# Folding the mLSTM memory, pairing the score products and reordering the opening of a two-layer decoder kernel

## The chip, the cores and the metric

The kernel runs on all 8 cores of one Trainium2 chip. Each core computes 64 token rows of the final output, and no core talks to another. The metric is the device time of the slowest core, in microseconds; the median of several runs is quoted.

## The reference

Two layers act on x (512 tokens, 1024 channels) with a condition vector c:

```
mod = silu(c) @ ada_w[layer] + ada_b[layer];  shift, scale, gate = split(mod, 3)
h   = rms_norm(x, ln_g) * (1 + scale) + shift
x   = x + gate * mixer(h)
```

The mixer of layer 0 multiplies h by one input matrix of 3072 columns. Its parts are the queries, keys, values and gate path (aq, ak, av, az) of 8 attention heads of width 64, and the input and gate path (bx, bz) of 4 mLSTM heads of width 128. For the mLSTM, bx passes a causal convolution of four taps and a SiLU, which gives xc. Then q = xc·wq, k = xc·wk, v = bx·wv with block-diagonal matrices, and per head

```
w[t,s] = (q_t . k_s) * exp(decay terms);   num_t = sum_s w[t,s] v_s;   den_t = sum_s w[t,s]
h_t = layer_norm(num_t / max(|den_t|, exp(-m_t)))
```

The mixer of layer 1 is a gated spatial unit with an input matrix of 3072 columns. Each mixer ends in an output matrix.

## The kernel before

All work of a core is written out by one list of jobs, `plan()` (L74 to L112). Every engine walks this list in its order and runs those jobs for which it has a function (`walk` at the end of each engine's block). So the list sets the order on TensorE (PE), ScalarE (ACT), VectorE (DVE), GpSimd (POOL) and on the DMA queue of SyncE (SP). An engine stands still at a wait until it is met, and all of its later jobs stand behind it.

**Weights.** They arrive in blocks of 1 MB in a ring of five slots, `raw`, in the order of `STREAM`, which is taken from the same list. SP issues block n only when block n-5 has been used up (L366 to L379). A "split" block is a half (512 of 1024 rows) of 512 columns of a weight matrix. ACT rounds it to `w_hi`, DVE subtracts to make `w_lo`, and PE multiplies three times, hi by hi, hi by lo and lo by hi (`gemm`, L581). `w_hi` and `w_lo` have three slots, so a split waits until PE has used the one three before it. An "ada" block belongs to the shift, scale and gate sums and is multiplied as it is by silu(c) (`ada_sums`, L780): eight products of 32 columns each in four column tiles of the array, after which ACT copies the sums to `ada_row` and PE turns them to columns (`mod_cols`, L544) or to a broadcast row (`gate_row`, L551). The last stretch uses "plain" blocks without a split (L607).

**The opening.** For layer 0 the shift and scale sums come in quarters (job "pre": two blocks, shift and scale, of 256 columns, L527). "premod" turns them to columns (L536), and DVE makes `mod` and `gain` (L1112 to L1117). "xn" multiplies a slice k of x by the reciprocal norm on DVE (L1101); "h" makes `h_hi` on ACT (L859), the exact h on DVE (L1145) and `h_lo` (L1080). One "xn" or "h" job covers two of the eight slices k. "gpart" (w, a) runs the 24 products of half w of the bx weights with the two slices 4w+2a and 4w+2a+1, so each gpart needs one quarter of the sums. The order in the list is:

```
pre 0 | premod 0 | fold | pre 1 | gpart 0,0 | premod 1 | pre 2 | premod 2 | gpart 0,1 | pre 3 | premod 3 | gpart 1,0 | gpart 1,1
```

**The mLSTM.** PE makes values for all tokens ("mv", L621, four small products for each of four token blocks), keys for all tokens ("mk", L628, one product of 512 columns per head) and queries of the core's own block ("mq", L633). "mst" makes the scores, "mpv" the weighted sums, "mstat" and "mnorm" (DVE, L1284 to L1305) the layer norm, and "hbt" turns the result (PE, L706).

**The attention.** For each head, "s" multiplies queries padded with zeros to 128 rows by the keys (L735) and adds a mask (L736); DVE takes the maximum, ACT the exponential, DVE normalizes ("p"), and PE turns it ("ptr").

Of the kernel before, what the change touches and what calls it, by code (L numbers as in the profile page):

```python
# [16 lines left out]
F32 = mybir.dt.float32  # L17
# [44 lines left out]
QC = D // 4  # L62
ADA = [(0, 2, 0), (0, 2, 1), (1, 0, 0), (1, 1, 0), (1, 0, 1), (1, 1, 1), (1, 2, 0), (1, 2, 1)]
# [10 lines left out]
def plan():  # L74


    s = [("stats",), ("rstd",), ("pre", 0, 0), ("pre", 0, 1), ("premod", 0), ("xn", 0, 2), ("h", 0, 2), ("part", 0, 0), ("fold",),
         ("xn", 2, 4), ("part", 0, 1), ("pre", 1, 0), ("pre", 1, 1), ("gpart", 0, 0), ("premod", 1), ("h", 2, 4), ("xn", 4, 6),
         ("pre", 2, 0), ("pre", 2, 1), ("premod", 2), ("gpart", 0, 1), ("part", 1, 0), ("h", 4, 6), ("xn", 6, 8), ("part", 1, 1),
         ("pre", 3, 0), ("pre", 3, 1), ("premod", 3), ("gpart", 1, 0), ("h", 6, 8), ("split", 2), ("gpart", 1, 1), ("split", 3),  # L80
# [6 lines left out]
    s += [("gemm", 7, 0), ("gate", 0), ("mv", 0), ("mv", 1), ("gates",), ("ada", 2), ("gemm", 7, 1), ("gtok",), ("mv", 2),  # L87
          ("mv", 3), ("lf",),
          ("gemm", 7, 2), ("cum",), ("mk", 0), ("mk", 1), ("gemm", 7, 3), ("arow",), ("mk", 2), ("mk", 3), ("gate", 1), ("mq",),
          ("early", 20), ("split", 10)]  # L90

    s += [("gemm", 8, 0), ("split", 11), ("gemm", 9, 0), ("knorm",), ("ada", 3), ("mcol",), ("gemm", 10, 0), ("qt",),
          ("bzt",), ("azt",), ("gemm", 10, 1), ("kt", 0), ("kt", 1), ("kt", 2), ("kt", 3), ("mb",), ("mod", 2), ("gemm", 10, 2)]
    s += [("s", 0), ("s", 1), ("mst", 0), ("p", 0), ("mst", 1), ("p", 1), ("ada", 4), ("gemm", 10, 3), ("split", 12),
          ("mst", 2), ("ptr", 0),
          ("s", 2), ("mst", 3), ("ptr", 1), ("s", 3), ("p", 2), ("split", 13), ("gemm", 11, 0)]
    s += [("mpv", 0), ("mpv", 1), ("ptr", 2), ("s", 4), ("p", 3), ("mpv", 2), ("mpv", 3), ("ptr", 3), ("mod", 3), ("ada", 5),
          ("s", 5), ("p", 4),
          ("gemm", 11, 1), ("mstat",), ("ptr", 4), ("s", 6), ("p", 5), ("gemm", 11, 2), ("mnorm",), ("ptr", 5), ("s", 7), ("p", 6),
          ("hbt",),  # L100
          ("mod", 4), ("gemm", 11, 3), ("p", 7), ("y", 4, 8), ("ptr", 6), ("pv", 0), ("pv", 1), ("ptr", 7), ("split", 14),
          ("y", 0, 2),
          ("gemm", 12, 0), ("pv", 2), ("pv", 3), ("early", 21), ("y", 2, 4), ("mod", 5), ("split", 15), ("gemm", 13, 0),
# [15 lines left out]
for _job in SCHED:  # L119
    if _job[0] == "pre":  # L120
        STREAM.append(_job)
    elif _job[0] == "ada":
        STREAM += [(*_job, 0), (*_job, 1)]
# [7 lines left out]
def products():  # L131

    one = {"stats": "dve", "fold": "dve", "pre": "act", "premod": "dve", "mod": "dve", "gate": "dve", "mk": "act", "mq": "act",
# [21 lines left out]
    return made  # L155

# [11 lines left out]
def build(nc, x_t, x_own, weights, ada_first, ada, cols_in, gate_b, ln_gb, spatial_t, out):  # L168
    with ExitStack() as ctx:
# [39 lines left out]
        c_pad = sb("c_pad", [P, KT, 32])  # L209
# [33 lines left out]
        mk, vatt = mk_v, mk_v  # L243
# [13 lines left out]
        qt = flat_wbd[:, 512:1536].rearrange("p (h q) -> p h q", h=AH)  # L257
# [14 lines left out]
        def col(name, n=0, k=1):  # L272
# [11 lines left out]
        part_done = sem("part_done")  # L284
# [7 lines left out]
        h_hi_ready, h_exact, h_ready = sem("h_hi_ready"), sem("h_exact"), sem("h_ready")  # L292
# [5 lines left out]
        sq_summed, qk_var, qk_ln, qk_ready, qt_zero = (sem("sq_summed"), sem("qk_var"), sem("qk_ln"), sem("qk_ready"),  # L298
                                                       sem("qt_zero"))
# [59 lines left out]
        def _(sp):  # L359
            for a in range(2):  # L360
                sp.dma_start(act[:, KH * a:KH * a + KH, :], x_t[:, KH * a:KH * a + KH, :]).then_inc(x_in[a], 16)
            for n, (kind, m, kh) in enumerate(STREAM):
                if n >= RAW:
# [3 lines left out]
                    if last[0] == "pre":  # L367
                        sp.wait_ge(psum_ready, READY[last])
                    elif last[0] == "ada":
                        sp.wait_ge(psum_ready, READY[last[0:2]])  # L370
# [15 lines left out]
        def _(pool):  # L386
            count = [0]

            def link(ins):
# [8 lines left out]
                               pattern=[[-1, P]], channel_multiplier=1).then_inc(consts, 1)  # L398

# [7 lines left out]
            for name, dst in (("wqkv_t", wbd_t), ("wqkv", wbd)):  # L407
                small = col(name, 0, 48).rearrange("p (m h o) -> p m h o", m=3, h=MH)
                for m in range(3):
                    for h in range(MH):  # L410
                        last = pool.tensor_tensor(dst[:, m, h, :].rearrange("p (b o) -> p b o", o=4),
                                                  small[:, m, h:h + 1, :].to_broadcast((P, 32, 4)),
                                                  block_diag.rearrange("p (b o) -> p b o", o=4), ALU.mult)
# [1085 lines left out]
```

## Time and profile before

| what | value |
|---|---|
| runs | 250.52, 250.63, 252.71 us (median 250.63) |
| the profiled execution | 252.31 us, its span 250.6 us on the slowest core |
| spans of the 8 cores | 246.6 to 250.6 us |
| PE, DVE, ACT, POOL busy | 91%, 55%, 46%, 14% of the span |
| bytes read from HBM | 63.66 MB |

The span is the time from the first to the last instruction of the slowest core, which here is core 3. Busy time of PE is that of its matmuls, which are pipelined and whose ends are modelled, so that one matmul's record overlaps the next by about 0.15 us. An fp32 product leaves two records, a transpose or a product of rounded halves one.

### The profile page before, as it was taken

The numbers are of one execution on the slowest core, as the hardware profiler recorded it, in microseconds if no ns is written. First come the engines' busy times: TensorE is split into PE (matmuls) and PEld (weight loads), VectorE is DVE, ScalarE is ACT, GpSimd is POOL, SyncE is SP. The second block draws the span as 40 slices with busy tenths as digits, with TensorE's granted clock in tenths as the row PEclk, the third lists the DMA queues.
The fourth block names the chain that finished last, engine by engine and source line by source line (L and its number), as shares of the span: only waits on it lengthen the run. The fifth ranks groups of instructions, "written<-read, shape, count | busy, mean of one in ns | idle before, by whom it ended". The sixth has DMA issues, their size and how long they took to land.

```text
span 250.6 us, 3394 instructions; the slowest of 8 cores (246.6 to 250.6 us)
## 1 busy us (share of the span) xinstructions
PE 226.9 (91%) x1257; PEld 152.1 (61%) x1257; DVE 137.5 (55%) x274; ACT 115.6 (46%) x197; POOL 36.0 (14%) x67
## 2 busy tenths in 40 slices
PE   0397899899999899999999999999999599999893
PEld 0136486588676684967687678677785178634230
DVE  0338807865779981319821686488769649221202
ACT  2544305381653492656558536252655556323100
POOL 4698020200000000001001000000005600061000
PEclk9998589999999999999999999999999769888887
DMA  6999999999699999932994096690269899999921
GB/s 213 289 319 349 348 279 252 354 358 314 166 335 331 335 333 335 337 118 52 307 303 177 3 260 243 212 313 24 86 238 296 239 318 304 302 350 345 348 111 42
DMA packets 9408, 64.13 MB, mean 256 GB/s; under 512 B 1072, under 2 KB 1200, under 8 KB 1968
## 3 DMA queue, kind: packets, MB, share of 16 engines
q1 hardware_dynamic: 8064, 57.94, 70.6%
q10 hardware_dynamic: 720, 3.89, 4.8%
q0 software_dynamic: 608, 2.10, 2.9%
q8 instruction: 10, 0.16, 0.2%
q14 instruction: 6, 0.05, 0.1%
HBM read 63.66 MB, written 0.26 MB: 255 GB/s over the span
## 4 chain that ended last, share of the span: by engine, by line
PE 69%; DMA 17%; DVE 7%; ACT 4%; issue 1%; SPq 0%; ACTq 0%; DVEq 0%
PE bank L581 32%; PE bank L607 10%; DMA raw<-ada 7%; DMA raw<-ada_first 7%; PE bank L780 4%; DMA cols<-cols_in 3%; PE bank L706 3%; PE bank L735 3%; PE bank L504 3%; DVE w_lo L1080 2%; PE bank L751 2%; PE bank L761 1%; PE bank L621 1%; PE bank L698 1%; PE bank L688 1%
## 5 line engine op out<-in xcount | busy, mean ns | idle before, releaser
L581 PE MATMUL bank<-w_hi,h_hi 128*128 128x512 f32 x120 | 49.5, 413 | 0.0
L1080 DVE TENSOR_TENSOR w_lo<-raw,w_hi 128x1024 fp32r<-128x1024 f32 x38 | 44.6, 1219 | 8.5 <-ACT w_hi L826 8.5
L581 PE MATMUL bank<-w_lo,h_hi 128*128 128x512 f32 x120 | 47.3, 394 | 0.0
L581 PE MATMUL bank<-w_hi,h_lo 128*128 128x512 f32 x120 | 47.2, 394 | 0.0
L826 ACT ACTIVATE w_hi<-raw 128x1024 fp32r<-128x1024 f32 x40 | 39.9, 1049 | 8.8 <-PE bank L581 7.4
L581 PEld LDWEIGHTS bank<-w_hi,h_hi 128*128 128x128 f32 x120 | 22.8, 190 | 9.9 <-issue 5.6
L581 PEld LDWEIGHTS bank<-w_lo,h_hi 128*128 128x128 f32 x120 | 22.8, 190 | 5.1
L581 PEld LDWEIGHTS bank<-w_hi,h_lo 128*128 128x128 f32 x120 | 22.8, 190 | 4.6 <-issue 0.2
L607 PE MATMUL bank<-raw,bx_kt 128*64 128x512 f32 x72 | 19.7, 700 | 0.7 <-ACT bx_kt L826 0.7
L780 PE MATMUL bank<-raw,c_pad 128*32 128x512 f32 x128 | 16.6, 627 | 3.6 <-DMA raw<-ada 3.6
L504 PE MATMUL bank<-at_h_hi,ones 128*128 128x512 f32 x8 | 6.7, 1023 | 10.4 <-DVE at_h_hi L1090 10.4
L826 ACT ACTIVATE ada_row<-bank 128x256 f32<-128x256 f32 (+1 forms) x16 | 7.6, 483 | 18.3 <-PE bank L780 12.1
L581 PE MATMUL bank<-h_hi,w_hi 128*128 128x512 f32 x32 | 13.7, 428 | 0.0
L607 PEld LDWEIGHTS bank<-raw,bx_kt 128*64 128x64 f32 x72 | 6.2, 157 | 12.2 <-issue 11.2
L581 PE MATMUL bank<-h_hi,w_lo 128*128 128x512 f32 x32 | 13.2, 412 | 0.0
L581 PE MATMUL bank<-h_lo,w_hi 128*128 128x512 f32 x32 | 13.2, 412 | 0.0
L859 ACT ACTIVATE h_hi<-act,mod,gain 128x512 fp32r<-128x512 f32 x8 | 6.1, 809 | 15.2 <-DVE gain L1117 11.6
L527 PE MATMUL bank<-raw,c_pad 128*32 128x256 f32 x128 | 10.1, 446 | 3.2 <-DMA raw<-ada_first 3.1
L1172 DVE TENSOR_REDUCE qs<-pt_a 128x8 f32<-128x512 f32 x5 | 3.4, 684 | 14.3 <-ACT pt_a L893 14.3
L504 PEld LDWEIGHTS bank<-at_h_hi,ones 128*128 128x128 f32 x8 | 2.4, 318 | 13.6 <-issue 12.2
L981 ACT ACTIVATE act<-bank,mx,qs 128x512 f32<-128x512 f32 x8 | 6.2, 779 | 9.6 <-DVE mx L1336 9.6
L1335 DVE TENSOR_REDUCE mx<-bank 128x1 f32<-128x512 f32 x8 | 5.5, 691 | 9.2 <-PE bank L736 9.2
(245 smaller groups left out, 341.6 us busy)
## 6 DMA issues: line engine op xcount, KB each, us to landing
raw<-weights SPq DMA_DIRECT2D x29, 1024.0 KB, 10.7
raw<-ada SPq DMA_DIRECT2D x16, 1024.0 KB, 9.1
raw<-ada_first SPq DMA_DIRECT2D x8, 1024.0 KB, 15.8
act<-x_t SPq DMA_DIRECT2D x2, 1024.0 KB, 8.5
act<-weights ACTq DMA_DIRECT2D x1, 1024.0 KB, 5.9
vals_probs<-weights ACTq DMA_DIRECT2D x1, 1024.0 KB, 8.6
act<-ln_gb POOLq DMA_DIRECT2D x2, 512.0 KB, 16.7
pt_a<-weights ACTq DMA_DIRECT2D x1, 1024.0 KB, 13.9
```

What stands on the lines that cost most here:

```text
L504: last = pe.matmul(b[:, :], ones[:, :], sq[:, 2 * n, :], start=n == 0, stop=n == KT // 2 - 1)
L527: last = pe.matmul(b[32 * j:32 * j + 32, 0:QC], c_pad[:, k, :], block[:, k, :], start=k < 4, stop=k >= 4, tile_position=(0, 32 * j))
L581: last = pe.matmul(b[:, :], lhs, rhs, start=first and i == 0 and n == 0, stop=final and i == KH - 1 and n == 2)
L607: last = pe.matmul(b[OWN_T * side:OWN_T * side + OWN_T, :], left[:, place[0], place[1]], block[:, 2 * kk + side, :], start=IS_FIRST[w] and ...
L706: last = pe.transpose(b[:, P * q:P * q + P], src(q), ident[:, :])
L735: pe.matmul(b[:, :], qt[:, h, :], kt[:, h // 2, :], start=True, stop=False)
L780: last = pe.matmul(b[32 * j:32 * j + 32, :], c_pad[:, KH * kh + j, :], raw[:, s, j, :], start=kh == 0, stop=kh == 1, tile_position=(0, 32 ...
L826: return nc.scalar.activation(dst, src, ACT.Copy)
L859: nc.scalar.activation(h_hi[:, k, :], act[:, k, :], ACT.Identity, bias=mod[:, 0, k:k + 1], scale=gain[:, 0, k:k + 1]).then_inc(h_hi_ready, 1)
L981: nc.scalar.activation(probs[:, h % 3, :], bank(("s", h))[:, :], ACT.Exp, bias=mx[:, 1, h:h + 1], scale=qs[:, 3, 32 + h:33 + h], accum_out ...
L1080: return v_e.tensor_tensor(dst, whole, hi.bitcast(F32), ALU.subtract)
L1335: link(v_e.reduce_max(mx[:, 0, h:h + 1], b[:, :], AX_X))
```

## The change

**The memory is folded.** Keys are no longer made: the queries are multiplied by wq and then by the transpose of wk ("mq", then the new "mqk"), and the scores are taken against xc itself. Values are not made either: "mv" now only turns bx, the weighted sums are taken over bx, and two new jobs turn the four sums ("mnt") and multiply them by wv ("mnv"). "mstat" then follows "mnv".

**The score products are paired.** Queries are no longer padded. The two heads of a pair are multiplied at once, each in its own half of the rows of the array.

**Shift and scale sums share a bank.** `c_pad` has 33 columns, so that a window of 32 of them puts silu(c) in row 0 or in row 1. The blocks of shift and scale accumulate into one bank, one ACT copy takes both, and a product with two columns turns both. This holds for the quarters and for the layer-1 pairs (2,3) and (4,5), whose four blocks now come together in the stream.

**The opening.** PE starts with 16 products of ones by ones. The order is now:

```
warm | pre 0 | premod 0 | fold | gpart 0,0 | pre 1 | premod 1 | gpart 0,1 | pre 2 | premod 2 | gpart 1,0 | pre 3 | premod 3 | gpart 1,1
```

ACT copies the sums of quarter 0 before it takes the reciprocal norm. The gain is multiplied into x together with the reciprocal norm, `h_hi` then adds the shift alone, and `h_lo` is one instruction.

**The rest.** Layer 1's input is turned by transposes instead of products; POOL writes its block-diagonal constants in 5 instructions instead of 24 and no longer zeroes `qt`; the early load of weight block 20 moves from behind "mq" to behind the last "mst"; the jobs of the softmax stretch are put in another order.

```diff
+    s = [("warm",), ("stats",), ("pre", 0), ("premod", 0), ("rstd",), ("xn", 0, 2), ("part", 0, 0), ("h", 0, 2), ("fold",),
+         ("part", 0, 1), ("gpart", 0, 0), ("pre", 1), ("premod", 1), ("xn", 2, 4), ("h", 2, 4),
+         ("gpart", 0, 1), ("pre", 2), ("premod", 2), ("part", 1, 0), ("xn", 4, 6), ("h", 4, 6), ("part", 1, 1),
+         ("gpart", 1, 0), ("pre", 3), ("premod", 3), ("xn", 6, 8), ("h", 6, 8), ("split", 2), ("split", 3), ("gpart", 1, 1),
+         ("split", 4)]
...
+    s += [("gemm", 7, 0), ("gate", 0), ("gate", 1), ("mv", 0), ("mv", 1), ("gates",), ("ada", 2), ("gemm", 7, 1), ("gtok",), ("mv", 2),
+          ("mv", 3), ("lf",),
+          ("gemm", 7, 2), ("cum",), ("mq",), ("gemm", 7, 3), ("arow",), ("mqk",), ("split", 10)]
...
+    s += [("s", 0), ("s", 1), ("mst", 0), ("p", 0), ("mst", 1), ("p", 1), ("ada", 4), ("gemm", 10, 3), ("split", 12),
+          ("ptr", 0), ("ptr", 1), ("s", 2), ("s", 3), ("mst", 2), ("p", 2), ("mst", 3), ("p", 3), ("early", 20), ("split", 13), ("gemm", 11, 0)]
+    s += [("mpv", 0), ("mpv", 1), ("ptr", 2), ("ptr", 3), ("s", 4), ("s", 5), ("mpv", 2), ("p", 4), ("mpv", 3), ("p", 5),
+          ("gemm", 11, 1), ("mnt",), ("ptr", 4), ("ptr", 5), ("mnv",), ("mstat",), ("s", 6), ("s", 7), ("p", 6), ("gemm", 11, 2), ("mnorm",), ("p", 7),
           ("hbt",),
+          ("mod", 4), ("gemm", 11, 3), ("y", 4, 8), ("ptr", 6), ("pv", 0), ("pv", 1), ("ptr", 7), ("split", 14),
...
+            def c_at(k, row):
+                return c_pad[:, k, 1 - row:33 - row]
...
+            def warm():
+                b = fresh(pe, ("stats",))
+                pe.wait_ge(consts, 1)
+                for _ in range(WARM):
+                    pe.matmul(b[:, 0:P], ones[:, :], ones[:, :], start=True, stop=True)
...
+                for which in range(2):
+                    s = landed(pe, ("pre", q, which))
...
+                        last = pe.matmul(b[32 * j:32 * j + 32, 0:QC], c_at(k, which), block[:, k, :],
+                                         start=which == 0 and k < 4, stop=which == 1 and k >= 4, tile_position=(0, 32 * j))
...
+                    last = pe.transpose(b[:, P * h:P * h + P], bx[:, h, 3 + P * t:3 + P * t + P], ident[:, :])
...
+            def m_queries_keys():
+                b = fresh(pe, ("mqk",))
+                after_emptied(pe, ("mq",))
+                for h in range(MH):
+                    last = pe.matmul(b[:, P * h:P * h + P], wbd[:, 1, h, :], mq[:, h, :], start=True, stop=True)
...
+            def sums_values():
+                b = fresh(pe, ("mnv",))
+                after_emptied(pe, ("mnt",))
+                for h in range(MH):
+                    last = pe.matmul(b[:, P * h:P * h + P], mq[:, h, :], wbd[:, 2, h, :], start=True, stop=True)
...
+                for e in range(2):
+                    b = fresh(pe, ("s", h + e))
+                    r = slice(DA * e, DA * e + DA)
+                    pe.matmul(b[:, :], qt[r, h // 2, :], kt[r, h // 2, :], start=True, stop=False,
+                              tile_position=(DA * e, 0))
+                for e in range(2):
+                    pe.matmul(bank(("s", h + e))[:, :], ident_bf[:, :], mask_bf[:, :, :].rearrange("p s q -> p (s q)"),
+                              start=False, stop=True).then_inc(psum_ready, 1)
...
             def x_norm(k0, k1):
+                dve.wait_ge(mod_ready, k0 // 2 + 1)
                 for k in range(k0, k1):
-                    v_e.tensor_tensor(act[:, k, :], act[:, k, :], rstd, ALU.mult).then_inc(xn_ready, 1)
+                    v_e.scalar_tensor_tensor(out=act[:, k, :], in0=act[:, k, :], scalar=gain[:, 0, k:k + 1], in1=rstd,
+                                             op0=ALU.mult, op1=ALU.mult).then_inc(xn_ready, 1)
...
+                    v_e.scalar_tensor_tensor(out=h_lo[:, k, :], in0=act[:, k, :], scalar=mod[:, 0, k:k + 1],
+                                             in1=h_hi[:, k, :].bitcast(F32), op0=ALU.add, op1=ALU.subtract).then_inc(h_ready, 1)
```

## Rows read from the trace of the kernel before

**Rows 1.** The page, part 4: who holds the chain that ended last.

```profile
PE 69%; DMA 17%; DVE 7%; ACT 4%; issue 1%; SPq 0%; ACTq 0%; DVEq 0%
```

**Rows 2.** Stretches: length; busy PE, PEld, DVE, ACT, POOL; clock, DMA share, GB/s.

```profile
124.00:192.20 68.20, 67.53 (x433) 52.53 (x433) 42.52 (x108) 36.34 (x78) 2.57 (x3) 1.00 0.60 195
192.20:205.00 12.80, 9.90 (x54) 4.59 (x53) 7.97 (x15) 5.80 (x14) 5.91 (x5) 0.73 0.90 277
```

**Rows 3.** PE in order of time, opening: start, length, what, records, idle before.

```profile
17.10 2.27 PE L527 MATMUL bank<-raw,c_pad 128*32 128x256 f32 x32
...
24.45 1.94 PE L527 MATMUL bank<-raw,c_pad 128*32 128x256 f32 x16 [1.16 <-DMA raw<-ada_first]
...
29.35 0.79 PE L581 MATMUL bank<-h_hi,w_hi 128*128 128x512 f32 x1
...
36.95 0.95 PE L536 MATMUL bank<-ones,ada_row 128*128 128x1 f32 x8
37.82 1.93 PE L527 MATMUL bank<-raw,c_pad 128*32 128x256 f32 x32
...
41.31 0.47 PE L581 MATMUL bank<-h_hi,w_hi 128*128 128x512 f32 x1
...
48.85 1.07 PE L527 MATMUL bank<-raw,c_pad 128*32 128x256 f32 x16 [0.81 <-DMA raw<-ada_first]
...
50.88 0.47 PE L581 MATMUL bank<-h_hi,w_hi 128*128 128x512 f32 x1
```

**Rows 4.** The chain of waits in order of time: start, length, what, records.

```profile
51.02 16.48 PE bank L581 x72
...
82.16 1.06 PE bank L780 x8
...
92.47 1.78 PE bank L621 x16
...
106.60 1.81 PE bank L628 x4
...
129.94 1.75 PE bank L706 x16
...
136.23 0.86 PE bank L735 x2
137.30 0.86 PE bank L735 x2
...
140.16 1.85 PE bank L780 x16
...
199.99 3.71 PE bank L761 x16
```

**Rows 5.** ACT in order of time, opening.

```profile
17.94 0.63 ACT L830 ACTIVATE pt_a<-pt_a 128x512 f32<-128x512 f32 x1 [3.25 <-DVE pt_a L1093]
...
38.39 1.52 ACT L859 ACTIVATE h_hi<-act,mod,gain 128x512 fp32r<-128x512 f32 x2 [8.52 <-DVE gain L1117]
39.81 0.36 ACT L826 ACTIVATE ada_row<-bank 128x256 f32<-128x256 f32 x1
```

**Rows 6.** DVE in order of time, opening.

```profile
21.50 0.69 DVE L1077 SCALAR_TENSOR_TENSOR pt_a<-pt_a 128x512 f32<-128x512 f32 x1
...
38.19 0.16 DVE L1117 TENSOR_TENSOR gain<-gain,cols 128x2 f32<-128x2 f32 x1
```

**Rows 7.** The page, part 5: the group of all `w_lo` instructions.

```profile
L1080 DVE TENSOR_TENSOR w_lo<-raw,w_hi 128x1024 fp32r<-128x1024 f32 x38 | 44.6, 1219 | 8.5 <-ACT w_hi L826 8.5
```

**Rows 8.** DVE in order of time, around the mLSTM's norm.

```profile
163.41 0.87 DVE L1284 BATCH_NORM_STATS2 st<-num 128x6 f32<-128x128 f32 x4
...
165.72 0.17 DVE L1297 TENSOR_SCALAR gt<-gt 128x4 f32<-128x4 f32 x1
...
168.47 1.11 DVE L1305 TENSOR_SCALAR num<-num,mv,gt 128x128 f32<-128x128 f32 x4
```

**Rows 9.** PE in order of time, the turning of the mLSTM's output.

```profile
170.37 0.60 PE L706 MATMUL bank<-ident,num 128*128 128x128 f32 x4
```

More of the change, by code:

```diff
@@ L131, in products @@
 def products():
-    one = {"stats": "dve", "fold": "dve", "pre": "act", "premod": "dve", "mod": "dve", "gate": "dve", "mk": "act", "mq": "act",
+    one = {"stats": "dve", "fold": "dve", "pre": "act", "premod": "dve", "mod": "dve", "gate": "dve", "mq": "act", "mqk": "act", "mnt": "act", "mnv": "act",
            "mv": "act", "gates": "act", "gtok": "dve", "cum": "dve", "arow": "dve", "mcol": "dve", "mb": "act",
@@ L155, in products, with row_of @@
     return made
+USED = {0: ("premod", 2), 1: ("premod", 3), 2: ("gate", 1), 4: ("gate", 0), 6: ("mod", 4), 7: ("mod", 2)}
+def row_of(n):
+    return n // 2 % 2 if n in PAIRS else n % 2
 PRODUCTS = products()
@@ L398, in _ @@
                                pattern=[[-1, P]], channel_multiplier=1).then_inc(consts, 1)
+            link(pool.memset(gate_sel[:], 0.0))
+            for g in range(4):
+                last = pool.affine_select(out=gate_sel[:], in_=gate_sel[:], compare_op=ALU.not_equal, fill=1.0,
+                                          base=-32 * g, pattern=[[-1, 8]], channel_multiplier=1)
+                if g < 3:
+                    link(last)
+            last.then_inc(sel_ready, 1)
             link(pool.memset(block_diag, 1.0))
@@ L760, in h1_turned @@
                 for q in range(4):
-                    last = pe.matmul(b[:, P * q:P * q + P], xn1[:, CH * half + P * q:CH * half + P * q + P],
-                                     col("turn", 0, P), start=True, stop=True)
+                    last = pe.transpose(b[:, P * q:P * q + P], xn1[:, CH * half + P * q:CH * half + P * q + P],
+                                        col("turn", 0, P))
                 last.then_inc(psum_ready, 1)
@@ L776, in ada_sums @@
                 b = fresh(pe, ("ada", n))
-                for kh in range(2):
-                    s = landed(pe, ("ada", n, kh))
-                    for j in range(KH):
-                        last = pe.matmul(b[32 * j:32 * j + 32, :], c_pad[:, KH * kh + j, :], raw[:, s, j, :],
-                                         start=kh == 0, stop=kh == 1, tile_position=(0, 32 * j))
+                rows = 1 + (n in PAIRS)
+                for row in range(rows):
+                    for kh in range(2):
+                        s = landed(pe, ("ada", n + row, kh))
+                        for j in range(KH):
+                            last = pe.matmul(b[32 * j:32 * j + 32, :], c_at(KH * kh + j, row), raw[:, s, j, :],
+                                             start=row == 0 and kh == 0, stop=row == rows - 1 and kh == 1,
+                                             tile_position=(0, 32 * j))
+                    if row < rows - 1:
+                        last.then_inc(ada_block, 1)
                 last.then_inc(psum_ready, 1)
```

228 lines of the change are left out of this document (97 added, 131 removed).

## The prediction

> **What bounds the kernel now.** I read the page's chain first. The reader is to see that TensorE (PE) holds 69% of it and DMA 17% [rows 1]: most of the time goes where PE works without a pause, and a smaller part where a block of weights is late. The stretches then tell where. From 124.0 to 192.2 us PE is busy for 67.5 of 68.2 us at the full clock while DMA is at 0.60 of its share [rows 2], so there every microsecond of PE work taken out moves the end, and transfers have room. PE in order of time shows how far forward this holds: until 48.85 it still stands ahead of blocks of the opening sums, and from 50.88 on the bx products run on, 72 of them in 16.48 us [rows 3, 4]. So there are two accounts: when the bx products end, and how much PE work and waiting lies behind them. The last stretch hangs on the blocks which the end of the middle sets free, and I let it move along with it.
>
> **Step 1, the opening: the chain of quarters.** Before, the sums of the next quarter were always multiplied ahead of the bx products of this one, so that the work of DVE and ACT on a quarter lay beside PE work. In the new order PE does gpart, then the sums of the next quarter, then needs exactly that quarter for the next gpart. PE works in order, so nothing covers the way between. Each of the three joints costs: the 32 records of a quarter's sums 1.93 us [rows 3]; ACT's copy 0.36 [rows 5]; the turn, which has half the products of the row with 0.95, 0.5 [rows 3]; `mod` and `gain`, from PE's end at 37.90 to 38.35, 0.45 [rows 3, 6]; xn as a product with two factors, as long as the same instruction at 21.50, 0.69 [rows 6]; `h_hi`, half of 1.52, 0.76 [rows 5]; `h_lo` as one instruction 0.69 [rows 6]; seven handovers at about 0.05. That is 5.7 us. In the second joint DVE also has a `w_lo` of 1.22 [rows 7] ahead of xn, so 6.9. Together 18.3.
>
> The start: the sums of quarter 0 end at 17.10 + 2.27 = 19.37 as before, since the second block lands then. ACT now copies them first (0.4) and then begins the reciprocal norm, so the warm products and faster statistics ahead of it gain nothing. From ACT's logarithm at 17.94 to DVE's last refinement, which ended at 22.19, 4.25 passed [rows 5, 6]. So 24.0, then two xn (1.4), `w_lo` (1.2) and `h_lo` (0.7): the first bx product at 27.3 instead of 29.35 [rows 3]. The first gpart took 36.95 - 29.35 = 7.6, partly at the low clock; the others take a third of 16.48, 5.5 [rows 3, 4]. The end of bx is then 27.3 + 7.6 + 3 x 5.5 + 18.3 = 69.7 us, against 50.88 + 11.0 = 61.9 before. **Term 1: +7.8.**
>
> **Step 2, the clock.** The same 16 records took 1.94 us at 24.45, behind a stretch of small products and waits, and 1.07 at 48.85: the 1.2 and the 2.4 GHz level [rows 3]. Around the waits from 192.2 to 205.0 the mean clock fell to 0.73 [rows 2]. A joint leaves PE 3.2 us without products but for the short turn, the second 4.4. No joint like it stands in the trace; the nearest rows are these two. Bounds: no fall (0), or all three joints, at what the first gpart took more than the others (2.1 each), 6.3. Falls depend on the moment, and the slowest of eight cores is measured; I take the middle between one and two. **Term 2: +3.1.**
>
> **Step 3, PE work behind bx.** "mv": two products in 1.78 become two sets of four transposes, 1.75 / 4 = 0.44 each; over both pairs 1.8 us less. "mk": two in 1.81, both pairs gone, 3.6 less [rows 4]. "mqk" and "mnv" have the form of half of that 1.78, and "mnt" is a set of transposes: 0.9 + 0.9 + 0.4 = 2.2 more. Two of four "mod" turns fall away at about 0.8 (the 0.95 of the same form less its overlap [rows 3]): 1.6 less. Scores: a head takes 137.30 - 136.23 = 1.07, of which 0.86 is the product and 0.21 the mask; a pair of heads whose products run at once takes 0.86 + 0.42 = 1.3 instead of 2.14; four pairs save 3.4 [rows 4]. Bounds: 0 if the two go one after the other, 3.4 if at once; I take 3.4, since the nearest row, the column tiles, does eight products of the same length in 1.85 [rows 4]. **Term 3: -8.2.**
>
> On the transposes, row and rule differ. The row has 16 in 1.75 us, 0.11 each, half of an fp32 product of the same size. The Trainium skill (TensorE: Matmul & The Clock Gate, Part 4) puts a 128x128 transpose at about 275 ns in a kernel. By that the 20 new ones behind bx would cost 3.3 us more, an estimate from that page, and the whole would come out 3 us slower; the row is this kernel's own, and it decides.
>
> **Step 4, a wait that is new.** "mstat" now stands behind "mnt" and "mnv", two PE jobs with two ACT copies, while "hbt" comes sooner after it. Behind "mnv": ACT's copy about 0.7 (as `h_hi`), the statistics on DVE from 163.41 to 165.89, 2.5 [rows 8]; then, in the list's order on DVE, two maxima of heads 6 and 7 and the normalization of 6, about 0.85 + 0.85 + 0.6; then four small steps of 0.2 and the row with 1.11 [rows 8]. Sum 7.4. PE has in that time one score pair, 1.3, and 12 products, 2.75: 4.05. Before, "hbt" ran at 170.37 with no wait [rows 9]. Queued behind the waiting "hbt" are "mod 4", 12 more products and the values, so the whole of PE. Bounds 0 and 4.5. **Term 4: +3.3.**
>
> **Step 5, transfers.** The order of the first ten blocks is kept, but those of quarter 2 are freed after gpart 0,1 and of quarter 3 after gpart 1,1's start, some 7 us later; SP is in order, so splits 2 to 5 and the first ada blocks land later by about what PE is late, and I count that at nothing beyond term 1. Blocks (3,0) and (3,1) now stand ahead of splits 10 and 11 and are needed at once: at the 277 GB/s of rows 2 a block takes 3.8 us. Against that goes the wait ahead of 82.16 [rows 4], which a later PE no longer has. Zero, with -0.7 and +3.8 as ends. ACT's load of block 20 now waits for the last "mst"; behind it stand a split and copies, but "mst" is over by then, and the DMA share of 0.60 has room for it. The POOL constants, `qt`, the smaller copies and the order of ptr, s and p lie beside PE work: nothing, and up to 0.5 without that cover. The blocks for the gate bias are issued some 5 us sooner by POOL and then compete with quarter 2, which is needed 7 us later than before.
>
> **Step 6, the tail.** The turning of layer 1's input takes 3.71 us at 199.99, in the stretch with clock 0.73 [rows 2, 4]. As transposes at the low level it takes about 1.8, at the high level the saving is 0.9. **Term 5: -1.9.**
>
> **Sum:** +7.8 +3.1 -8.2 +3.3 -1.9 = +4.1 us. The profiled execution took 252.31 us (span 250.6 and 1.7 around it) and would take 256.4. It lies 1.7 above the median of 250.63, so in terms of that I forecast **254.7 us**.
>
> **Rivals.**
> - *The clock holds in all three joints.* For it: PE does 1.9 us of sums in each. Against: the low rows at 24.45. Term 2 is 0: 251.6 us. Chance 20%.
> - *Faster: the opening's first part runs at the high clock and off DVE's back.* Place: from the first sums to gpart 0,0. The 16 products on constants keep the clock up: the first gpart 5.5 instead of 7.6. The refinement goes without POOL's writes beside it: 0.8 less. The two `w_lo` fall into waits: 1.2 less. Term 1 shrinks to 3.7 and term 2 to 0: 247.5 us. It decides once term 1 is below 4.3 with no fall. Against: between the sums of quarter 0 and the first gpart PE has little but "fold". Chance 17%.
> - *The row tiles do not overlap.* Term 3 loses 3.4: 258.1 us. No row shows a row tile. Chance 8%. The Trainium skill (TensorEngine Tiling, Key Properties) says that a change of tiling mode drains the engine; each pair changes it twice, and by that rule the time lies towards this one.
> - *The four blocks of a pair are late* at "ada 2", where PE runs behind DMA by little: +3.8, 258.5 us. Chance 7%.
>
> The forecast's own case has 48%.
>
> **Numbers.** 1% is 2.5 us, about what a measurement of this kernel can tell from no change. The range has its low end between the faster rival and the one whose clock holds, with most of term 1's uncertainty, 248.5; the high end takes three falls and one of the two slow rivals in part, 260. Faster by over 1% (under 248.1): the faster rival, 17%. Within 1%: the clock holds, 20%, and the low side of the forecast, 7%, so 27%. Slower by over 1%: 56%.
>
> **What would show it.** Step 1: the bx products end at 68 to 74 us, with three pauses of PE of about 3 us ahead of gparts, ended by `h_lo`. Step 2: sums or gpart products behind a pause at twice their length. Step 3: no "mk" records, mv at 0.44, a score pair at 1.3. Step 4: PE idle about 3 us ahead of the turn of `num`, ended by DVE. Step 5: no wait of over 1 us at the four blocks. Step 6: the turn of layer 1's input at half its time. The prediction is wrong if bx ends before 66 us or the pause ahead of the turn is missing.

## The result and the profile after

The changed kernel takes **269.16 us** (median of 4 runs, 268.13 to 270.20); the kernel before took 250.58 beside it. The ratio is **1.0737**, 95% interval 1.0693 to 1.0781: slower, as forecast, but by 18.6 us instead of 4, and outside the range. The profiled execution took 269.68 us with a span of 267.9. Each batch of experiments ran on one chip with its own runs of the kernel before (medians 252.97, 251.95, 252.06 and 250.90 us), so times are compared by ratio. The changed kernel itself was timed in the first batch only, so what an experiment gains on it is read across chips. Ratios and their intervals leave out runs in which one die's clock was disturbed, while a median beside them is that of all runs; of a_ada two undisturbed runs remain, of a_hbt and c4 one.

The page of the changed kernel, part 4, the shares of the chain that ended last:

```profile
PE 48%; DMA 24%; DVE 14%; ACT 6%; issue 3%; POOL 2%; SPq 0%; ACTq 0%; DVEq 0%; POOLq 0%
```

PE held 69% of that chain [rows 1]; now 48%, and DVE twice its share. PE in order of time shows where, first in the opening (start, length, what, records, idle time before it and what ended it):

```profile
28.43 0.77 PE L604 MATMUL bank<-h_hi,w_hi 128*128 128x512 f32 x1 [3.40 <-DVE h_lo L1187]
...
36.23 1.93 PE L548 MATMUL bank<-raw,c_pad 128*32 128x256 f32 x32
38.72 0.58 PE L559 MATMUL bank<-gate_sel,ada_row 128*128 128x2 f32 x4 [0.55 <-ACT ada_row L875]
42.22 0.47 PE L604 MATMUL bank<-h_hi,w_hi 128*128 128x512 f32 x1 [2.93 <-DVE h_lo L1187]
...
56.49 0.77 PE L604 MATMUL bank<-h_hi,w_hi 128*128 128x512 f32 x1 [3.96 <-DVE h_lo L1187]
...
69.95 0.47 PE L604 MATMUL bank<-h_hi,w_hi 128*128 128x512 f32 x1 [2.93 <-DVE h_lo L1187]
```

The four first products of a quarter each stand behind a pause ended by `h_lo`. Between 36.23 and 42.22 is one joint: sums, copy, turn, and the way over DVE and ACT, 5.99 us. The bx products end at 77.2 us instead of 61.9.

Stretches of the same core (length; busy PE, PEld, DVE, ACT, POOL with counts; granted clock, DMA share, GB/s) show what follows a pause:

```profile
42.22:49.69 7.47, 7.47 (x28) 5.70 (x32) 0.52 (x1) 0.00 (x0) 0.00 (x0) 0.77 0.43 156
190.07:196.90 6.83, 6.83 (x22) 5.58 (x21) 2.38 (x12) 0.00 (x0) 0.00 (x0) 0.50 0.00 0
232.20:250.00 17.80, 16.05 (x82) 6.75 (x84) 5.13 (x13) 5.47 (x8) 5.03 (x4) 1.00 1.01 336
```

The first holds a quarter's bx products, and from 49.48 on the start of the next sums: PE is busy throughout, yet the products take 7.26 us, since the mean clock of the stretch is 0.77. The second, behind the turn of the memory, runs wholly at 1.2 GHz. The third is the last stretch: DMA at its full share.

PE in order of time, middle of the changed kernel:

```profile
117.78 1.39 PE L826 MATMUL bank<-raw,c_pad 128*32 128x512 f32 x8 [2.44 <-DMA raw<-ada]
...
146.95 0.63 PE L732 MATMUL bank<-ident,act 128*128 128x128 f32 x4 [1.03 <-DVE gt L1310]
147.76 1.60 PE L732 MATMUL bank<-ident,act 128*128 128x128 f32 x12 [0.18 <-ACT wbd_q L1017]
...
153.97 1.13 PE L777 MATMUL bank<-bx_kt,wbd_q 64*128 64x512 f32 x4
155.03 0.61 PE L780 MATMUL bank<-mask_bf,ident_bf 128*128 128x512 bf16 x2
155.47 1.72 PE L714 MATMUL bank<-mq,act 128*128 128x128 f32 x14
...
189.59 0.70 PE L732 MATMUL bank<-ident,num 128*128 128x128 f32 x4 [3.07 <-DVE num L1344]
190.08 1.71 PE L567 MATMUL bank<-gate_sel,ada_row 128*128 128x2 f32 x8
```

Three waits stand here that the kernel before had not: for the fourth block of the pair "ada 2, 3", for the turns of k, and for `hbt`. The score pair (two products at once, then two masks) takes 1.50 us. DVE in order of time shows what `hbt` waits for:

```profile
185.14 0.17 DVE L1336 TENSOR_SCALAR gt<-gt 128x4 f32<-128x4 f32 x1
185.22 0.68 DVE L1374 TENSOR_REDUCE mx<-bank 128x1 f32<-128x512 f32 x1
...
187.23 0.49 DVE L1381 TENSOR_SCALAR act<-act,rs 128x512 f32<-128x512 f32 x1
187.64 0.15 DVE L1124 TENSOR_TENSOR gt<-gt 128x4 f32<-128x4 f32 x1
...
188.42 1.11 DVE L1344 TENSOR_SCALAR num<-num,mv,gt 128x128 f32<-128x128 f32 x4
```

The statistics end at 185.31; then, as DVE's list has it, come two maxima and a normalization of the scores, and only then the norm, at 187.64.

One core's rows can mislead, as the slowest of eight sets the time. This table has the medians over the eight cores of each profiled execution (us from the span's start). "gemm 12" and "gemm 16" are the starts of the first products with weight blocks 12 (layer 0's output matrix) and 16 (layer 1's input matrix); the last column says which cores had a granted clock of 0.81 in the last stretch (more on it at the end).

| kernel | bx ends | gemm 12 | gemm 16 | end | from gemm 16 | at 0.81 |
|---|---|---|---|---|---|---|
| before | 60.6 | 176.8 | 202.4 | 248.3 | 45.7 | all |
| changed | 75.0 | 195.8 | 220.2 | 264.1 | 43.9 | none |
| a_stagger | 62.7 | 185.2 | 210.2 | 256.4 | 45.6 | all |
| b_serial | 76.5 | 192.4 | 218.0 | 262.5 | 44.6 | 0 to 3 |
| a_fill | 70.4 | 190.5 | 215.7 | 261.2 | 45.7 | 0 to 5 |
| a_nowarm | 74.8 | 194.3 | 218.0 | 262.8 | 43.8 | none |
| a_hbt | 75.3 | 189.7 | 213.6 | 258.5 | 44.2 | none |
| a_ada | 75.7 | 192.8 | 218.6 | 264.4 | 45.8 | all |
| c1 | 62.7 | 177.2 | 201.1 | 246.8 | 44.7 | 0 to 3 |
| c2 | 60.7 | 175.8 | 200.2 | 245.4 | 44.9 | 0, 1, 6, 7 |
| c3 | 60.3 | 170.3 | 195.0 | 240.3 | 45.6 | 0 to 3, 6, 7 |
| c3_unpair | 60.7 | 175.0 | 199.7 | 243.7 | 43.7 | 0, 1 |
| c4 | 59.8 | 169.4 | 194.9 | 239.9 | 44.7 | 2, 3, 6, 7 |
| c4_again | 60.3 | 170.3 | 195.5 | 238.2 | 42.7 | none |

### The profile page after: what moved, and what is told of

It reads as the page before. It is cut to its first block, busy times and chain, and to the rows that moved or that the text cites. A ratio compares the mean times of both kernels' runs of the same rounds, so it can differ in the third digit from the quotient of the medians.

```text
span 267.9 us, 3298 instructions; the slowest of 8 cores (258.7 to 267.9 us)
## 1 busy us (share of the span) xinstructions
PE 225.5 (84%) x1245; PEld 152.1 (57%) x1245; DVE 135.7 (51%) x266; ACT 110.5 (41%) x189; POOL 29.3 (11%) x47
## 4 chain that ended last, share of the span: by engine, by line
PE 48%; DMA 24%; DVE 14%; ACT 6%; issue 3%; POOL 2%; SPq 0%; ACTq 0%; DVEq 0%; POOLq 0%
PE bank L604 26%; DMA raw<-weights 11%; DMA raw<-ada 9%; DVE w_lo L1129 5%; DMA act<-x_t 4%; PE bank L630 3%; PE bank L548 3%; PE bank L732 2%; PE bank L826 2%; POOL w_lo L471 2%; ACT w_hi L875 2%; PE bank L795 1%; PE bank L524 1%; PE bank L724 1%; PE bank L714 1%
## 5 line engine op out<-in xcount | busy, mean ns | idle before, releaser
L1129 DVE TENSOR_TENSOR w_lo<-raw,w_hi 128x1024 fp32r<-128x1024 f32 x38 | 44.7, 1219 | 10.6 <-ACT w_hi L875 10.6
L604 PE MATMUL bank<-w_hi,h_lo 128*128 128x512 f32 x120 | 48.3, 402 | 0.0
L604 PEld LDWEIGHTS bank<-w_hi,h_hi 128*128 128x128 f32 x120 | 23.5, 196 | 10.2 <-issue 5.1
L604 PE MATMUL bank<-h_hi,w_hi 128*128 128x512 f32 x32 | 16.0, 499 | 13.2 <-DVE h_lo L1187 13.2
L875 ACT ACTIVATE ada_row<-bank 128x512 f32<-128x512 f32 (+1 forms) x10 | 5.1, 510 | 48.9 <-PE bank L548 33.2
L630 PE MATMUL bank<-raw,bx_kt 128*64 128x512 f32 x72 | 16.9, 600 | 3.8 <-DMA raw<-weights 2.9
L604 PEld LDWEIGHTS bank<-h_hi,w_hi 128*128 128x128 f32 x32 | 7.9, 246 | 15.7 <-issue 10.0
L604 PE MATMUL bank<-h_lo,w_hi 128*128 128x512 f32 x32 | 15.2, 474 | 0.0
L604 PE MATMUL bank<-h_hi,w_lo 128*128 128x512 f32 x32 | 15.2, 474 | 0.0
L630 PEld LDWEIGHTS bank<-raw,bx_kt 128*64 128x64 f32 x72 | 5.0, 136 | 14.2 <-issue 7.4
L826 PEld LDWEIGHTS bank<-raw,c_pad 128*32 128x32 f32 x128 | 3.3, 109 | 16.6 <-DMA raw<-ada 9.1
L907 ACT ACTIVATE h_hi<-act,mod 128x512 fp32r<-128x512 f32 x8 | 5.5, 722 | 8.0 <-DVE act L1151 8.0
```

What stands on the lines that cost most here:

```text
L604: last = pe.matmul(b[:, :], lhs, rhs, start=first and i == 0 and n == 0, stop=final and i == KH - 1 and n == 2)
L630: last = pe.matmul(b[OWN_T * side:OWN_T * side + OWN_T, :], left[:, place[0], place[1]], block[:, 2 * kk + side, :], start=IS_FIRST[w] and ...
L826: last = pe.matmul(b[32 * j:32 * j + 32, :], c_at(KH * kh + j, row), raw[:, s, j, :], start=row == 0 and kh == 0, stop=row == rows - 1 and ...
L875: return nc.scalar.activation(dst, src, ACT.Copy)
L907: nc.scalar.activation(h_hi[:, k, :], act[:, k, :], ACT.Identity, bias=mod[:, 0, k:k + 1]).then_inc(h_hi_ready, 1)
L1129: return v_e.tensor_tensor(dst, whole, hi.bitcast(F32), ALU.subtract)
```

## The experiments

Names beginning with "a" alter the changed kernel, with "b" the kernel before; "c" are the changed kernel with several places reordered. The theory: the opening's order costs most, by its pauses and by the clock behind them; the middle's waits cost the rest, and the saved PE work is real. Rivals: the blocks' landings set both, or the clock falls for another reason.

**a_stagger: the opening's order put back.**

```
-  ("part",0,1), ("gpart",0,0), ("pre",1), ("premod",1), ... ("gpart",0,1), ("pre",2), ("premod",2), ...
-  ("gpart",1,0), ("pre",3), ("premod",3), ... ("gpart",1,1)
+  ("part",0,1), ("pre",1), ("gpart",0,0), ("premod",1), ... ("pre",2), ("premod",2), ("gpart",0,1), ...
+  ("pre",3), ("premod",3), ("gpart",1,0), ... ("gpart",1,1)
```

("split", 3) also goes back behind the last gpart.

> The changed kernel with one thing put back: the order of the opening, in which PE does the sums of the next quarter ahead of the bx products of this one (pre 1 | gpart 0,0 | premod 1, pre 2, premod 2 | gpart 0,1 | pre 3, premod 3 | gpart 1,0 | gpart 1,1). Theory A (the serial order is the main loss; it shows as three pauses of 3 to 4 us ahead of the bx products and the low clock behind them): bx ends at 62 to 66 us instead of 77.2 and the time is 253 to 258 us against 269.2. Theory B (the late bx is due to the landing of the blocks of the opening, whose gate-bias transfers now come earlier): bx still ends at 73 us or later, and the time stays at 265 or more.

260.38 us, ratio 1.0335 (1.0254 to 1.0415). The bx products end at 62.5 us on the slowest core, so theory A holds for the opening. But of 12.3 us there (medians) only 7.7 reached the end, 4.0% by the ratios, a little less than A said: 1.7 went ahead of gemm 12 and about 2 in the last stretch. Stretches of the slowest core's last part, the worst of the eight:

```profile
208.40:220.60 12.20, 8.94 (x37) 7.07 (x37) 5.94 (x9) 6.59 (x12) 0.00 (x0) 0.86 0.99 290
220.60:240.00 19.40, 19.40 (x78) 9.01 (x80) 4.09 (x10) 5.47 (x8) 5.03 (x4) 0.73 0.99 336
```

```profile
220.57 0.79 PE L604 MATMUL bank<-w_hi,h_hi 128*128 128x512 f32 x1 [3.23 <-DVE w_lo L1129]
```

DMA is full here, PE waits 3.23 us for one `w_lo` whose block lands late, and then works at a mean clock of 0.73 where the changed kernel had 1.00 (its stretch 232.20:250.00 above). From gemm 16 to the end this core takes 51.1 us; the other seven take 45.0 to 46.0.

**b_serial: the kernel before with gpart ahead of the next quarter's sums.**

```
-  ("pre",1,0), ("pre",1,1), ("gpart",0,0), ("premod",1), ...
+  ("gpart",0,0), ("pre",1,0), ("pre",1,1), ("premod",1), ...   (quarters 2 and 3 likewise)
```

As in the changed kernel, ("split", 3) stands ahead of the last gpart.

> The kernel before with one thing taken from the change: PE does the bx products of a quarter ahead of the next quarter's sums, so that quarter 1, 2 and 3 each have their whole way over ACT and DVE between their sums and their products. Theory A (this order is what moved bx from 61.9 to 77.2 us): bx ends at 74 to 78 us, with three pauses of about 3 us ahead of the products; the time rises by 8 to 13 us over the kernel before, less than bx moves, since the last stretch is bound by its transfers. Theory B (the order costs little where the rest of the opening is unchanged, as xn already stands ahead): bx ends at 66 us or earlier and the time is within 4 us of the kernel before.

267.22 us, ratio 1.0622 (1.0555 to 1.0689). PE in order of time, the three joints on core 7:

```profile
41.97 0.76 PE L581 MATMUL bank<-h_hi,w_hi 128*128 128x512 f32 x1 [3.41 <-DVE h_lo L1080]
...
56.18 0.47 PE L581 MATMUL bank<-h_hi,w_hi 128*128 128x512 f32 x1 [3.41 <-DVE h_lo L1080]
...
69.87 0.47 PE L581 MATMUL bank<-h_hi,w_hi 128*128 128x512 f32 x1 [3.41 <-DVE h_lo L1080]
```

bx ends at 75.8 to 77.7 on the eight cores. Theory A's mechanism is shown from the other side: this order alone makes the old kernel 6.2% slower. The discount for the last stretch (8 to 13 us) was too large: of 15.9 us at bx, 15.6 are still there at gemm 16, since a delay ahead of the transfers moves them too.

**a_fill: products of constants in the pauses.**

```
+  def fill(label, count):            # 12, 10, 14, 10 products of 128 columns
+      b = fresh(pe, label)
+      for _ in range(count):
+          pe.matmul(b[:, 0:P], ones[:, :], ones[:, :], start=True, stop=True)
   def gemm_part(w, part):
+      fill(...)
```

> The changed kernel with 12, 10, 14 and 10 products of constants (128 columns, results unused) put into the four pauses ahead of the bx products of a quarter. Theory A (the pauses let the clock fall, and a fall costs its gpart 1.8 to 2.3 us): the bx products of a quarter take 5.5 us instead of 7.3 to 7.8, bx ends at 69 to 72 us instead of 77.2, time 261 to 264 us. Theory B (the clock falls for another reason than these pauses, such as the short products of the sums): the falls stay, the products of constants themselves run at the low clock and outlast the pauses by up to 2 us each, and the time is 269 to 274 us.

266.18 us, ratio 1.0531 (1.0480 to 1.0582). PE in order of time, the first joint:

```profile
36.99 0.58 PE L560 MATMUL bank<-gate_sel,ada_row 128*128 128x2 f32 x4 [0.55 <-ACT ada_row L883]
37.43 2.48 PE L640 MATMUL bank<-ones 128*128 128x128 f32 x20
40.51 0.47 PE L605 MATMUL bank<-h_hi,w_hi 128*128 128x512 f32 x1 [0.60 <-DVE h_lo L1195]
```

No low stretch follows on any of the eight cores; this gpart takes 5.63 us instead of 7.26, and bx ends at 70.9 instead of 77.2. So the three falls are due to the pauses (theory A). The ratio fell by 2.1%, as A said if its 261 to 264 us are read against the kernel before on that chip. By the medians bx gained 4.6 us, of which 1.8 went in the last stretch, where six cores now had a granted clock of 0.81.

**a_nowarm: without the 16 first products of constants** (`WARM = 0`).

> The changed kernel without the 16 products on constants at its start. Theory A (they end at 7.1 us, the statistics run at the low clock anyway, and the first gpart waits for DVE): the first bx product moves by less than 1 us and the time by less than 1.5 from the changed kernel, which stood 7.4% over the kernel before. Theory B (they bring the high clock for the first sums): without them the statistics or sums take 1.5 us or more longer and the first bx product comes at 30 us or later.

267.74 us, ratio 1.0612 (1.0581 to 1.0644). The median over the cores of the first bx product is 26.65 us, against 26.95 in the changed kernel. So theory A holds for the first product: the products of constants gain nothing there. The ratio is 1.2% lower, more than the 1.5 us that A allowed, but on another chip; whether they cost something stays open.

**a_hbt: the turn of the memory behind gemm 11,3.**

```
-  ("hbt",), ("mod", 4), ("gemm", 11, 3), ("y", 4, 8),
+  ("mod", 4), ("gemm", 11, 3), ("hbt",), ("y", 4, 8),
```

> The changed kernel with the turn of the normalized memory (hbt) put behind the 12 products of gemm 11,3 instead of ahead of them. Theory A (the 3.07 us wait for DVE's normalization is a loss of its own, and the low clock of 6.8 us behind it costs 2.9 more): the wait shrinks to 0.3 or less, no fall at 190 us, time 263 to 265.5 us. Theory B (what stands behind it is then late by as much: y and the values wait, or the blocks of the tail land late anyway): the time is 267.5 us or more and a new pause of 2 us or more stands between 190 and 224 us.

261.50 us, beside 252.97 for the kernel before: a ratio of about 1.034, from one run. The turn stands in PE's order without a wait:

```profile
188.88 0.40 PE L603 MATMUL bank<-w_lo,h_hi 128*128 128x512 f32 x1
189.12 0.60 PE L731 MATMUL bank<-ident,num 128*128 128x128 f32 x4
```

On the slowest core the clock stays at 1.00 from 121 us to the end at 259.7, and gemm 11,3 to gemm 12 takes 6.40 us instead of 8.85. By the medians gemm 12 comes 6.1 us earlier, about the 3.07 + 2.9 of theory A: the wait and the low clock behind it are a loss of their own, and no new pause takes their place. That the one run gained more than A's range is not explained.

**a_ada: the pair one place later.**

```
-  ("gates",), ("ada", 2), ("gemm", 7, 1), ("gtok",),
+  ("gates",), ("gemm", 7, 1), ("ada", 2), ("gtok",),
```

> The changed kernel with the four blocks of the first pair (shift and scale sums of layer 1) multiplied one place later, behind gemm 7,1; the order of the transfers is the same. Theory A (the pair asks for its fourth block too early; the 2.44 us wait at 117.8 us and the low clock behind it cost 4): the wait is gone, the time is 264.5 to 266 us. Theory B (the transfers as a whole are behind there, and blocks held longer in their slots make split 10 and 11 late): a wait of 2 us or more comes back at gemm 8 to 10, and the time is 268 us or more.

267.51 and 268.66 us, ratios of about 1.058 and 1.062, which beside the first batch's 250.58 would be 265 to 266 us, as A said. The wait is not gone, but shrinks to 1.19 us on the slowest core, and the low stretch behind it is gone on all:

```profile
118.86 0.64 PE L826 MATMUL bank<-raw,c_pad 128*32 128x512 f32 x4 [1.19 <-DMA raw<-ada]
```
 By the medians gemm 12 comes 3.0 us earlier, and the last stretch, at 0.81 on all cores, takes 1.9 back. Theory A for the place and its clock; the rest of the wait suggests that the transfers are behind there as well, as in theory B, though no wait for a block came at gemm 8 to 10. In the changed kernel itself the four cores whose clock fell behind this wait are the four slowest, 265.0 to 267.9 us against 258.7 to 263.2.

**c1: opening, pair and hbt as above, and mb ahead of the turns of k.**

```
-  ("knorm",), ("mcol",), ... ("kt", 0), ("kt", 1), ("kt", 2), ("kt", 3), ("mb",), ("mod", 2), ("gemm", 10, 2)
+  ("mcol",), ("knorm",), ... ("mb",), ("mod", 2), ("kt", 0), ("kt", 1), ("kt", 2), ("kt", 3), ("gemm", 10, 2)
```

> The changed kernel with four places of its order altered together: the opening as in the kernel before, the pair ada 2 and 3 behind gemm 7,1, the turn hbt behind gemm 11,3, and the maxima's row (mb) and mod 2 ahead of the turns of k, whose normalization DVE has then finished. Theory A (the folded memory and the score pairs do save 7 us of PE work behind bx, and in the changed kernel waits and low clocks hid it): gemm 12 starts at 172 to 175 us (178.1 in the kernel before), and the time is 247 to 251 us, 0 to 2.5% under the kernel before on the same chip. Theory B (the work saved does not reach the end, since the transfers of the last stretch set it): gemm 12 starts at 172 to 175 us, but the waits for blocks behind gemm 15 grow by as much and the time is within 1% of the kernel before.

251.16 us, ratio 0.9974 (0.9929 to 1.0020). gemm 12 starts at 177.2 (median), later than either theory said: the last of the four edits made a wait of its own, the same as in c2 below.

**c2: c1 with the gate bias's transfers later.**

```
+  pool.wait_ge(xn_ready, KT)
   pool.dma_start(gate_bc[:, :], ...)      # and the two for layer 1
   ...
-  pool.wait_ge(xn_ready, KT)
```

> The kernel of the run before this one (c1) with POOL's three transfers of the gate bias issued behind the last xn instead of ahead of it, so at about 50 us instead of 19. Theory A (these transfers run beside the second block of quarter 1 and hold it up): pre 1,1 lands at 27.5 to 28.5 us instead of 30.2, the first gpart starts at 29.5 to 30, bx ends up to 2.5 us earlier, and the time falls by 0 to 2 us. Theory B (quarter 1's block is late by the sum of bytes ahead of it alone): its landing moves by less than 0.7 us and the time by less than 1.

248.56 us, ratio 0.9849 (0.9800 to 0.9898). By the medians block (1,1) lands at 28.3 us instead of 30.4, block (2,1) at 34.1 instead of 37.2, and bx ends 2.0 earlier: theory A. The end came 1.4 us earlier, 1.2% by the ratios. The kt wait, in PE's order of time:

```profile
131.62 1.16 PE L731 MATMUL bank<-ident,act 128*128 128x128 f32 x8 [2.70 <-ACT wts L995]
```

The row of mb takes the bank that a later turn needs, and ACT empties it only after its exponentials.

**c3: only mod 2 ahead of the turns; gate 1 behind the gates.**

```
-  ("mb",), ("mod", 2), ("kt", 0), ..., ("kt", 3), ("gemm", 10, 2)
+  ("mod", 2), ("kt", 0), ..., ("kt", 3), ("mb",), ("gemm", 10, 2)
-  ("gate", 0), ("gate", 1), ("mv", 0), ("mv", 1), ("gates",),
+  ("gate", 0), ("mv", 0), ("mv", 1), ("gates",), ("gate", 1),
```

> The order of c2 with two places altered: of what stands between gemm 10,1 and gemm 10,2 only mod 2 goes ahead of the turns of k, and mb stands behind them as in the changed kernel (in c1 and c2, mb's bank was emptied late by ACT's exponentials and the turns waited 2.70 us); and gate 1 stands behind the gates' products, whose bank waited 1.54 us for DVE. Theory A (both waits were made by the order and go): the kt wait falls to 0.3 us or less, the wait at 95 us goes, gemm 12 starts at 172.5 to 174.5 us instead of 176.6, and the time is 1.5 to 3 us below c2: 245.5 to 247.5 us, about 2 to 2.6% under the kernel before. Theory B (the last stretch is bound by its transfers, which start when split 14 is done): gemm 12 moves as in A, but the time stays within 1 us of c2's 248.6.

**246.00 us, ratio 0.9714** (0.9661 to 0.9767): faster than both kernels. gemm 12 starts at 172.5 on the slowest core (178.1 before), and the way from bx to gemm 12 takes 110.0 us (medians) against 116.2: this is the saved PE work arriving. Theory A: gate 1's wait is gone, and the turns have none:

```profile
126.32 0.95 PE L566 MATMUL bank<-gate_sel,ada_row 128*128 128x2 f32 x8
127.36 1.97 PE L731 MATMUL bank<-ident,act 128*128 128x128 f32 x16
```

**c3_unpair: each mask directly behind its head's product.**

```
   for e in range(2):
       pe.matmul(b, qt[r, ...], kt[r, ...], start=True, stop=False, tile_position=(DA * e, 0))
-  for e in range(2):
-      pe.matmul(bank(("s", h + e)), ident_bf, mask_bf, ...)
+      pe.matmul(b, ident_bf, mask_bf, ...)
```

> c3 with the mask's product of a head put directly behind that head's score product, so that the two score products of a pair (on the two row tiles) no longer stand side by side in PE's order. Theory A (two row tiles run at once only when their products follow each other; a pair then takes 1.50 us from start to the next job, and apart 2.1): a pair takes 2.1 us, gemm 12 comes 2.2 to 2.8 us later than in c3 and the time rises by 1.5 to 3 us. Theory B (a score product is shorter because it has 64 rows, at once or not): a pair keeps its 1.5 us and the time stays within 0.7 us of c3.

249.14 us, ratio 0.9868 (0.9841 to 0.9894). PE in order of time, one pair:

```profile
131.24 1.12 PE L776 MATMUL bank<-bx_kt,wbd_q 64*128 64x512 f32 x2
132.29 0.39 PE L778 MATMUL bank<-mask_bf,ident_bf 128*128 128x512 bf16 x1
132.61 1.12 PE L776 MATMUL bank<-bx_kt,wbd_q 64*128 64x512 f32 x2
133.67 0.39 PE L778 MATMUL bank<-mask_bf,ident_bf 128*128 128x512 bf16 x1
133.90 0.50 PE L713 MATMUL bank<-mq,act 128*128 128x128 f32 x3
```

Theory A, and more: two records take 1.12 us alone, as four do side by side. A pair takes 2.66 us (131.24 to 133.90), 1.16 more than paired, and 0.52 more than the two full products of before, 1.07 each [rows 4]. gemm 12 comes 4.7 us later by the medians, four times that.

**c4 and c4_again: c3 with 6 products of constants ahead of each wait for quarter 1's blocks.** The same program, timed twice.

```
+  if q == 1:
+      f = fresh(pe, ("premod", 1))
+      for _ in range(6):
+          pe.matmul(f[:, 0:P], ones[:, :], ones[:, :], start=True, stop=True)
   s = landed(pe, ("pre", q, which))
```

> c3 with 6 products of constants ahead of each of the two waits for quarter 1's blocks (1.2 and 2.2 us in c2, the low clock from 23.2 to 33.5 us). Theory A (these waits keep the clock low, so that the first gpart and quarter 1's sums run at half speed): the low stretch ends by 30 us, bx ends 1 to 2.5 us earlier than in c3, and the time falls by 0.5 to 2 us. Theory B (the clock fell before these waits, in the statistics' stretch, and the added products run at the low level themselves and end behind the landing): bx ends 0 to 1.5 us later than in c3 and the time is the same or up to 1.5 us longer.

> The same program as c4, timed in more rounds, since its first three left its gain over c3 (1.1 us between the medians) unproven. Theory A (the products of constants ahead of quarter 1's blocks shorten the low stretch from 10.2 to 6.8 us and so the way to the last stretch): 243.5 to 245.5 us, 2.6 to 3.4% under the kernel before, with the upper end of the interval below c3's 0.9714. Theory B (c4 and c3 are equal, and the first rounds drew better cores): 245.5 to 246.5 us, a ratio within 0.3% of c3's.

c4 took 244.89 us, c4_again 243.20 with a ratio of 0.9709 (0.9662 to 0.9756). That is c3's ratio: theory B of the second expectation. The low stretch did shorten (22.4 to 32.7 us in c3, 21.7 to 28.5 in c4), but bx ends within 0.5 us of c3's (medians), where theory A of the first expectation had 1 to 2.5 us.

## Why the prediction was wrong, by its own steps

The span grew by 17.3 us instead of 4.1: 15.3 up to the end of bx, 3.4 from there to gemm 16, and 1.4 less behind it.

- **Step 1, the chain of quarters: mechanism right.** The joints took 5.99, 7.01 and 5.99 us, 19.0 together for the 18.3 of the sum, ended by `h_lo` as said. The first bx product came at 28.43 instead of 27.3, since two xn, a `w_lo` and `h_lo` had to wait a little longer for the refinement. Term 1 measured 9.8 instead of 7.8. a_stagger and b_serial show its cause from both sides.
- **Step 2, the clock: the term that was mis-sized in the opening.** I took the middle of no fall and three, 3.1. All three joints fell, on all eight cores, and the three gparts took 7.26, 7.47 and 7.28 us where 5.5 was counted: 5.5. a_fill shows that the pauses do it. So bx ended at 77.2 us, behind the 68 to 74 that the prediction named. The bound of 6.3 was right; halving it was not: the nearest row, the clock around 24.45 [rows 3], already showed the low level behind such a stretch, and the rival "the clock holds" had no row of its own. The slowest of eight cores also draws the worst of it: in one execution bx ended between 74.2 and 78.0 us.
- **Step 3, PE work: right in kind, short by 1.8.** From the end of bx to gemm 16 the slowest core took 3.4 us more; waits grew by 8.7 (step 5) and low clock cost 2.0 more (10.2 us of it at half speed, 5.1, against 6.3 busy us in the low stretch of before, 3.1). So the work, with layer 1's turn, was 7.3 us less, against 8.2 + 0.9. A pair saves 2.14 - 1.50 = 0.64 us and not 0.85, which is 0.9 for four: two changes of tiling mode had no price in the sum. The other 0.9 is spread and not traced. A head alone on a row tile takes 1.37 us with its mask in c3_unpair, against 1.07 for the full product [rows 4]. The rule of the Trainium skill (TensorEngine Tiling (Array Packing), Key Properties) that a change of mode drains the engine agrees with these 0.30 us, though no run separates a drain from another cost of the small tile. The rival that the tiles do not overlap is refuted by the 1.13 us for four records.
- **The transposes.** The row decided rightly. A group of 48 of them in the changed kernel has a mean of 276 ns, near the 275 that the Trainium skill gives (TensorE: Matmul & The Clock Gate, Part 4), but each starts about 0.12 us behind the last (16 in 1.97 us in c3): here 276 ns is the length of one record, not what it costs in a row of them.
- **Step 4, hbt: the wait right (3.07 for 3.3), the price half.** Behind it the clock fell for 6.8 us, wholly at 1.2 GHz, which is another 3.4 us; I had charged step 2 for such falls and not this step. a_hbt removes both.
- **Step 5, transfers and order: wrong, and the largest miss of the middle.** Waits from the end of bx to gemm 16 grew from 4.3 to 13.0 us, 8.7, and only hbt's were in the sum. The rest: 0.31 + 2.44 for the pair (the fourth rival, given 7%, with low clock behind it), 1.21 for the turns of k, 0.69 more for "ada 1", 0.88 for layer 1's turn, 0.44 for `h_lo`, less 0.34 elsewhere. The kt wait is a cover that I did not cost: with "ada 3" gone from ahead of gemm 10,0, PE reaches the turns 1.9 us sooner while DVE still normalizes k; c3 puts 0.95 us of cover back and it is gone. The gate bias's transfers were harmless here, as said: the last block of quarter 2 landed at 37.4 us (median) and its sums began at 49.48. But with the opening's order put back they held back the blocks of quarters 1 and 2 by 1 to 3.5 us and bx by 2.0 (c1 against c2).
- **Step 6, the tail:** the turn runs at the high clock and saves 1.9 us or more, as said, and then waits 0.88 for DVE.

The clock in the middle came to 2.0 us more instead of 1.0 less. So of the 13.2 us missed, 4.4 are the opening (2.0 its chain, 2.4 its clock), 5.4 waits, 3.0 clock, 1.8 work, and the last stretch took 1.4 back. The direction came from step 1 and was argued rightly; the sum failed in treating waits and clock as separate risks with half a chance each, when each of the three joints and the wait for hbt brought its fall on all eight cores, and the wait for the pair on four.

What stays open: which 0.9 us of PE work was not saved, and why the clock of the last stretch differs from run to run (below).

## What to carry to other kernels

In an order written out by hand for an engine that works strictly in order, work whose inputs pass over two other engines must stand one stage behind the work that makes them; here moving three groups of sums behind the products was 6% of the time. A pause of the matrix engine like those of 2.9 to 4.0 us here is to be costed with the half-speed stretch that follows it, and a block of work that is moved away is to be costed as cover for whatever waited behind it. The same saved work did not show in the changed kernel's time and made c3 2.9% faster than before, once the opening's order was put back and the waits for the pair's blocks, for hbt and for the turns of k were gone.

## What the hardware showed beside

In the last 40 us some cores have a granted clock of 0.81, as the kernel before has here:

```profile
213.80:235.00 21.20, 21.20 (x95) 8.74 (x95) 3.48 (x11) 5.45 (x7) 5.03 (x4) 0.81 1.00 337
```

The table shows three things. It comes to the two cores of a pair together, of 0 and 1, 2 and 3, 4 and 5, 6 and 7. It sets the last stretch: from gemm 16 to the end the 24 cores with it in c1, c2, c3, c4, b_serial and c3_unpair take 45.0 to 47.5 us, one 50.0, while the 24 without take 40.8 to 45.3. And it is not bound to one kernel: c4 had it on four cores, c4_again, the same program, on none. The Trainium skill (TensorE: Matmul & The Clock Gate, Why this matters for your kernels) tells one to expect a clock of 13/16 once three or more cores of a die are busy; 0.81 is that figure, but here all eight cores were busy in every run, and in four executions none showed it. The changed kernel is among these, while the kernel before had it on all eight cores. So the 1.4 us by which its last stretch was shorter are likely this clock, and so is part of what a_stagger and a_fill gained and lost again there; no run shows it with all else equal. What sets it off no run here separates.
